# One layer of a GLA, stick-breaking and memory-attention hybrid on 8 cores: the GLA state laid out as diagonal blocks for the last stage

**Profile.** One profiled execution on the slowest core, in us unless ns is written; L12 is line 12 of the kernel. 1 busy time (PEld: TensorE's weight loads), 2 busy tenths in 40 slices (PEclk: granted clock), 3 DMA queues, 4 the chain that ended last, 5 costly groups with the idle time before them and its releaser, 6 DMA issues. The chain is left out here.

```text
span 394.1 us, 7039 instructions; the slowest of 8 cores (389.5 to 394.1 us)
## 1 busy us (share of the span) xinstructions
PE 363.2 (92%) x2828; PEld 349.8 (89%) x2828; DVE 273.9 (69%) x473; ACT 214.5 (54%) x383; POOL 31.4 (8%) x57
## 2 busy tenths in 40 slices
PE   2989999997899999999999999999697999979992
PEld 2989999987899999999999999999687899966881
DVE  2667998755978767785876768778465877527456
ACT  3477898734654454445445465364758777315301
POOL 8500000025300000000000000000120000000002
PEclk9999999999999999999999999999999999999898
DMA  7888760015030020303002032423087686700002
GB/s 196 230 262 274 247 198 2 0 35 189 5 107 2 3 106 2 108 0 108 2 7 102 2 106 74 142 91 124 0 294 240 226 308 169 261 0 2 0 0 106
DMA packets 7105, 42.66 MB, mean 108 GB/s; under 512 B 913, under 2 KB 1186, under 8 KB 2594
## 3 DMA queue, kind: packets, MB, share of 16 engines
q1 hardware_dynamic: 6642, 41.18, 32.3%
q10 hardware_dynamic: 432, 1.05, 0.7%
HBM read 41.18 MB, written 1.05 MB: 107 GB/s over the span
## 5 line engine op out<-in xcount | busy, mean ns | idle before, releaser
L825 ACT ACTIVATE beta<-zs 128x512 f32<-128x512 f32 x32 | 19.2, 598 | 57.9 <-PE zs L1092 55.3
L971 DVE TENSOR_TENSOR wT_lo<-tb,wT_hi 128x512 fp32r<-128x512 f32 x32 | 22.1, 691 | 31.3 <-ACT wT_hi L854 30.9
L961 DVE TENSOR_TENSOR_SCAN prod<-keep,carry 128x256 f32<-128x256 f32 x56 | 38.9, 736 | 0.0
L854 ACT ACTIVATE wT_hi<-tb 128x512 fp32r<-128x512 f32 x32 | 19.2, 598 | 31.5 <-PE tb L1102 31.3
L1487 PE MATMUL mt<-kd_hi,x_hi 128*128 128x256 f32 x112 | 31.6, 282 | 2.8 <-DVE kd_lo L1370 1.8
L1076 PE MATMUL k_ps<-wvka_hi,x_hi 128*128 128x272 f32 x112 | 33.4, 298 | 0.3 <-PEq L91 0.3
L1076 PE MATMUL k_ps<-wvka_lo,x_hi 128*128 128x272 f32 x112 | 32.4, 289 | 0.0
L1076 PE MATMUL k_ps<-wvka_hi,x_lo 128*128 128x272 f32 x112 | 32.3, 288 | 0.0
L1076 PE MATMUL kt_ps<-x_hi,wk_hi 128*128 128x256 f32 x112 | 32.2, 287 | 0.0
L1076 PE MATMUL v_ps<-wvka_hi,x_hi 128*128 128x256 f32 x112 | 32.0, 286 | 0.0
L1076 PE MATMUL kt_ps<-x_lo,wk_hi 128*128 128x256 f32 x112 | 31.8, 284 | 0.0
(11 more groups left out here) (323 smaller groups left out, 1233.5 us busy)
## 6 DMA issues: line engine op xcount, KB each, us to landing
x_raw<-in_xT SPq DMA_DIRECT2D x7, 1024.0 KB, 5.8
x_raw<-in_x_pre SPq DMA_DIRECT2D x7, 1024.0 KB, 6.8
x_raw<-in_w_gate SPq DMA_DIRECT2D x4, 1024.0 KB, 5.6
wo_raw<-in_w_out SPq DMA_DIRECT2D x4, 1024.0 KB, 10.2
x_raw<-in_w_vka SPq DMA_DIRECT2D x2, 1056.0 KB, 6.8
x_raw<-in_x_gk SPq DMA_DIRECT2D x4, 512.0 KB, 7.5
x_raw<-in_w_own SPq DMA_DIRECT2D x2, 1024.0 KB, 9.9
x_raw<-in_w_gv SPq DMA_DIRECT2D x2, 1024.0 KB, 8.5
```

Source lines behind the costliest of these rows:

```text
L825: nc.scalar.activation(beta[:, s], z, ACT.Sigmoid, scale=SCALE)
L854: nc.scalar.activation(wT[0][:, n % 2], tb[:, :].rearrange("p (i t q) -> p i t q", i=2, t=TILES), ACT.Copy).then_inc(wt_rounded, 1)
L961: last = nc.vector.tensor_tensor_scan(prod[:, s, t, 0:OWN][:, ::-1], k, k, 1.0 if j == 0 else before[:, t, :], ALU.mult, ALU.bypass)
L971: nc.vector.tensor_tensor(wT[1][:, n % 2], tb[:, :].rearrange("p (i t q) -> p i t q", i=2, t=TILES), wT[0][:, n % 2].bitcast(F32), ALU.sub ...
```

**Timings so far.**

| | us |
|---|---|
| time, median of 3 runs | 395.68 (395.56 to 396.58) |
| time of the profiled execution | 395.8 |
| its span, slowest core (core 0) | 394.1 |
| spans of the 8 cores | 389.5 to 394.1 |
| TensorE (matmul) busy | 363.2 (92%) |
| VectorE busy | 273.9 (69%) |
| ScalarE busy | 214.5 (54%) |
| GpSimd busy | 31.4 (8%) |

**Reference program.**

```python
proj = x @ w_in                     # gla q, k, v, gate, decay; stick-breaking q, k, v, gate; memory q, gate
def step(S, inp):                   # S: (B, 4 heads, 64, 128), GLA state
    qb, kb, vb, gb = inp
    G = jnp.cumsum(gb, axis=2)
    o_inter = jnp.einsum('bhck,bhkv->bhcv', qb * jnp.exp(G), S)
    ...                             # A = decayed causal q k^T
    o_intra = jnp.einsum('bhij,bhjv->bhiv', A, vb)
    k_dec = kb * jnp.exp(G_last[:, :, None, :] - G)
    S = jnp.exp(G_last)[..., None] * S + jnp.einsum('bhck,bhcv->bhkv', k_dec, vb)
    return S, o_inter + o_intra
o_gla = rms_norm_per_head(o_gla) * gla_nw
y = concat(o_gla * silu(g_gla), o_sb * silu(g_sb), o_mem * silu(g_mem)) @ w_out
x = layer_norm(ALPHA * x + y)
```

**Change tried.** The state moves out of its own tensor into the words of `k_all` that held the keys of pairs 4 and 5: 128 rows, 2 tiles, 2 pairs of heads, 256 columns. GpSimd fills them with zeros when `decay_keys(5)` has read them. The even head of a pair stands in rows 0 to 63 and columns 0 to 127, the odd one in rows 64 to 127 and columns 128 to 255. `attend` then has one product of 128 rows and 256 columns for each pair of heads, in place of two of 64 rows and 128 columns, and behind them the four products of `att` with `gv`, with no semaphore between. `update_state` has four operations of 64 rows in place of two of 128.

```diff
--- before.py
+++ after.py
@@ -1163,7 +1163,7 @@
             weighted_sum(NUNIT - 1)
 
 
-def gla_prefix(nc, ins, x_hi, x_lo, x_words, wk, k_all, ga_all, ident, later, ones, w2, low_0, k_ps, state, gate, gv, mem_out, o_sb, w_raw, loads):
+def gla_prefix(nc, ins, x_hi, x_lo, x_words, wk, k_all, ga_all, ident, later, ones, w2, low_0, k_ps, gate, gv, mem_out, o_sb, w_raw, loads):
 
 
 
@@ -1177,6 +1177,7 @@
         sem = lambda n: ctx.enter_context(nc.semaphore(n))
         X_AT = lambda p: (NPRE + len(GATE_COLS) + 1 + p) % 2
         K_READ = 2 * D // (2 * HW)
+        state = state_of(k_all)
         x_raw = [x_words[:, X_AT(n), 0:2 * D].rearrange("p (i d) -> p i d", d=D) for n in range(2)]
         own_hi, own_lo = x_hi[:, X_OWN], x_lo[:, X_OWN]
         g_hi, g_lo = own_parts(x_hi), own_parts(x_lo)
@@ -1214,7 +1215,7 @@
         mt_taken = [sem("mt_taken_act"), sem("mt_taken_dve")]
         later_loaded = sem("later_loaded")
         w_rounded, w_split = sem("wo_early_rounded"), sem("wo_early_split")
-        s_ready, s_done = sem("gs_ready"), sem("gs_done")
+        s_ready, s_done, state_set = sem("gs_ready"), sem("gs_done"), sem("state_set")
         v1_ready, v1_taken = sem("v1_ready"), sem("v1_taken")
         mem_turned, ahead_gated, ahead_rounded = (sem(n) for n in ("mem_turned", "ahead_gated", "ahead_rounded"))
 
@@ -1257,6 +1258,9 @@
                 cols, _ = low_columns(b)
                 nc.gpsimd.tensor_copy(low_t[HALF:HALF + RANK, cols], low_t[0:RANK, cols].bitcast(F32)).then_inc(low_copied, 1)
             pool.wait_ge(low_copied, KC // 2 - 1)
+            pool.wait_ge(kd_done, K_READ + TILES)
+            nc.gpsimd.memset(state, 0.0).then_inc(state_set, 1)
+            pool.wait_ge(state_set, 1)
 
         @block.scalar
         def _(act):
@@ -1426,11 +1430,12 @@
             dve.wait_ge(m_done, NPRE)
             for b in range(1, KC // 2, 2):
                 nc.vector.tensor_copy(mt_sb[:, 2 * b:2 * b + 2, :], mt[:, 2 * b:2 * b + 2, :]).then_inc(mt_taken[1], 1)
+            dve.wait_ge(state_set, 1)
             dve.wait_ge(s_ready, 1)
             for half in range(2):
 
                 rows = slice(half * DK, (half + 1) * DK)
-                nc.vector.tensor_copy(state[rows, 0, :, :], s_ps[rows, :, half * DV:(half + 1) * DV]).then_inc(s_done, 1)
+                nc.vector.tensor_copy(state[rows, 0, :, half * DV:(half + 1) * DV], s_ps[rows, :, half * DV:(half + 1) * DV]).then_inc(s_done, 1)
             dve.wait_ge(s_done, 2)
             dve.wait_ge(w_split, len(W_EARLY))
 
@@ -1550,6 +1555,11 @@
     return [w[:, :, :, :].rearrange("p a k c -> p (a k c)").rearrange("p (n d) -> p n d", d=D) for w in wk]
 
 
+def state_of(k_all):
+
+    return k_all[:, 2 * D // (2 * HW):][:, 0:TILES].rearrange("p n i c -> p n (i c)").rearrange("p n (a d) -> p n a d", a=PAIRS)
+
+
 def own_parts(x):
 
     return x[:, X_OWN].rearrange("p k t -> p (k t)").rearrange("p (s k t) -> p s k t", s=TILES, t=P)
@@ -1567,7 +1577,7 @@
                                    ALU.subtract)
 
 
-def finish_own(nc, ident, gate, gv, qs, att, kd, end_decay, o_sb, state, x_hi, x_lo, wk, w_raw, x_own, nw, ln_w, ln_c, out):
+def finish_own(nc, ident, gate, gv, qs, att, kd, end_decay, o_sb, k_all, x_hi, x_lo, wk, w_raw, x_own, nw, ln_w, ln_c, out):
 
 
     AHEAD = range(GLA_H, KC)
@@ -1606,7 +1617,7 @@
         turned_bank = (4, 6)
         w_rounded, w_split = sem("wo_rounded"), sem("wo_split")
         consts_set = sem("consts_set")
-        o_even, o_ready, st_ready, st_done = sem("o_even"), sem("o_ready"), sem("st_ready"), sem("st_done")
+        o_ready, st_ready, st_done = sem("o_ready"), sem("st_ready"), sem("st_done")
         squared, mean_ln, rms_done, refined, o_read = (sem(n) for n in ("squared", "mean_ln", "rms_done", "rms_refined", "o_read"))
         mt_ready, gated_done, hi_done, lo_done = (sem(n) for n in ("mt_ready", "gated_done", "hi_done", "lo_done"))
         y_ready, y_read, stats_done, aggregated, var_ln, rstd_done, dev_refined, scaled, weighted, shifted, final, out_stored = (
@@ -1684,8 +1695,10 @@
             def update_state():
                 dve.wait_ge(st_ready, 1)
                 for a in range(PAIRS):
-                    last = nc.vector.scalar_tensor_tensor(state[:, 1, a, :], state[:, 0, a, :], end_decay[:, a:a + 1],
-                                                          st_ps[:, a * DV:(a + 1) * DV], ALU.mult, ALU.add)
+                    for half in range(2):
+                        rows, cols = slice(half * DK, (half + 1) * DK), slice(half * DV, (half + 1) * DV)
+                        last = nc.vector.scalar_tensor_tensor(state[rows, 1, a, cols], state[rows, 0, a, cols], end_decay[rows, a:a + 1],
+                                                              st_ps[rows, a * DV:(a + 1) * DV], ALU.mult, ALU.add)
                 last.then_inc(st_done, 1)
 
             def split_w(first, end):
@@ -1776,16 +1789,12 @@
 
                 if s:
                     pe.wait_ge(st_done, 1)
-                for h in (0, 2, 1, 3):
-                    rows, a = head_rows(h), h // 2
-                    if h == 1:
-                        pe.wait_ge(o_even, s + 1)
-                    nc.tensor.matmul(o_bank[s][:, h * DV:(h + 1) * DV], qs[rows, s, a * P:(a + 1) * P],
-                                     state[rows, s, a, :], start=True, stop=False)
+                for a in range(PAIRS):
+                    nc.tensor.matmul(o_bank[s][:, a * 2 * DV:(a + 1) * 2 * DV], qs[:, s, a * P:(a + 1) * P], state[:, s, a, :],
+                                     start=(a == 0), stop=False, skip_group_check=True)
+                for h in range(GLA_H):
                     last = nc.tensor.matmul(o_bank[s][:, h * DV:(h + 1) * DV], att[:, s, h, :], gv[:, s, h * DV:(h + 1) * DV],
-                                            start=False, stop=True)
-                    if h == 2:
-                        last.then_inc(o_even, 1)
+                                            start=False, stop=(h == GLA_H - 1), skip_group_check=True)
                 last.then_inc(o_ready, 1)
 
             def turn_mixed(s):
@@ -1865,9 +1874,9 @@
                  *((w_raw[:, k:k + quarter], ins["w_out"][:, k:k + quarter]) for k in (4, 6, 0, 2)),
                  (nw[:, :], ins["gla_norm_w"].rearrange("o (p a) -> p (o a)", a=1)),
                  (ln_w[:, :], ins["ln_g"][0].partition_broadcast(P)), (ln_c[:, :], ins["ln_b"][0].partition_broadcast(P))]
-        gla_prefix(nc, ins, x_hi, x_lo, x_raw, wk, k_all, ga_all, ident, later, ones, w2_parts, low_0, k_ps, state, gate, gv, mem_out, o_sb, w_raw, loads)
+        gla_prefix(nc, ins, x_hi, x_lo, x_raw, wk, k_all, ga_all, ident, later, ones, w2_parts, low_0, k_ps, gate, gv, mem_out, o_sb, w_raw, loads)
         middle.close()
-        finish_own(nc, ident, gate, gv, qs, att, kd, end_decay, o_sb, state, x_hi, x_lo, wk, w_raw, x_own, nw, ln_w, ln_c, out)
+        finish_own(nc, ident, gate, gv, qs, att, kd, end_decay, o_sb, k_all, x_hi, x_lo, wk, w_raw, x_own, nw, ln_w, ln_c, out)
 
 
 def build_program(nc):
```

**After the run.** Run time went down by 0.8%.

| | before | after |
|---|---|---|
| time, median of 9 runs of each, us | 396.58 | 393.46 |
| ratio (95% interval) | | 0.992 (0.990 to 0.994) |
| span of the profiled execution, slowest core | 394.1 (core 0) | 391.8 (core 3) |
| from the first product of the last stage to the end, each core | 38.3 to 38.5 (core 0: 40.0) | 34.9 to 35.1 |

The change is faster by 0.8%, about 3.2 us.

The account below looks back on a forecast made before the run. TensorE's chain of waits from about 354 us was taken as the bound: two attends at 0.85 us save 1.7 us, less 0.1 us for small delays, so 395.68 - 1.6 = 394.1 us, range 393.3 to 395.3 us.

Parts of the forecast that it names:

- The last stage is a chain on TensorE, and what its attend blocks lose comes off the end.: From about 354 us waits lie on TensorE almost unbroken until VectorE's tail; two attends lose 1.7 us off the end.
- The att products keep their price.: In each attend, the products of att with gv were to stay at about 0.42 us each.
- Twice the columns cost hardly more: In attend, a state product of 256 columns was put at 0.457 us, against 0.415 us for 128 columns.
- The 0.75 us that was credited to merging: Per attend, four state products of 1.66 us in all go and two merged ones of 0.91 us come.
- About 0.1 us at the semaphore between even and odd heads goes.: In each attend, about 0.1 us at the semaphore was to go with its restart.
- The memset on GpSimd and the smaller updates on VectorE stay off the path.: Memset on idle GpSimd; two more VectorE state-update operations, perhaps 0.4 us, delaying weight splits that have more lead than that.
- The strongest way to a slower time: Denser products bring every slow core another low-clock stretch, taking 1.7 us back, ending near 396.9 us; slower given 0.04.

**Why the prediction was right in its direction and its range, and short in its sum.**

The main cause of the measured outcome: before, products of 64 rows (queries with the state) and of 128 rows (att with gv) alternated on TensorE, and at each of the 16 changes of rows in the two attend blocks the engine lost about 0.2 us. The change gives all these products 128 rows. With 128 rows for every product and no semaphore between even and odd heads, but the old order and the old eight products of 128 columns per block, the kernel took 391.83 us where the kernel before took 396.13 us (ratio 0.990, 0.988 to 0.993), and the block took 1.78 us in place of 3.46 us. With the 64 rows and the semaphore kept and only the order changed, the block took 2.69 us with four changes of rows and 2.49 us with two. The change itself measured a ratio of 0.992 (0.990 to 0.994).

The Trainium skill states a drain at such a place in its page "TensorEngine Tiling (Array Packing)", section "Key Properties": changing the tiling mode, and not just the tile, drains TensorE. The runs agree with it in the time lost: 0.21 us from 128 to 64 rows and 0.20 us back, between float32 products whose own time is 0.22 us.

Point by point:

- The last stage is a chain on TensorE, and what its attend blocks lose comes off the end. Right. Both blocks lost 3.46 - 1.75 = 1.71 us, 3.42 us together, and the last stage became about 3.4 us shorter on the seven cores that were at full clock in it (38.3 to 38.5 us before, 34.9 to 35.1 us after).
- "The att products keep their price." This is the step that failed, and with it the sum: 1.6 us were forecast and about 3.2 us measured. They went from 0.42 us to 0.22 us each, 4 x 0.20 = 0.80 us per block, which is nearly all of the missing half (0.85 us forecast per block, 1.71 us measured). The prediction took the 0.42 us of a product in the old order for the product's own time, since it was the same with 64 and with 128 rows. It was 0.22 us of the product and 0.20 us of the change beside it.
- "Twice the columns cost hardly more", 0.457 us against 0.415 us, so merging two state products pays. The price of the wide product was near the truth: 0.86 / 2 = 0.43 us (0.457 us came from the duration of a timeline row, which counts the overlapping end of its last product too: the four records that take 0.86 us in the chain after fill a timeline row of 1.02 us). The reason was wrong. A product of 128 columns costs 0.22 us where its neighbours have the same rows, so twice the columns cost twice the time here, and one merged product replaces two of half its price. With the state products left apart at 128 rows the block took 1.78 us, merged 1.75 us. The 0.75 us that was credited to merging came from the four changes into 64 rows.
- About 0.1 us at the semaphore between even and odd heads goes. Right in size: 0.04 us of issue and 0.07 us longer for the product behind it; 8 x 0.2 + 0.11 = 1.71 us, which is the whole loss of a block. What the semaphore costs by itself is open: where the state products were grouped, the step over it to the other 64 rows, with no change of the number of rows, cost 0.31 us. Either the semaphore costs 0.31 us and hides the change of rows that falls together with it, or the move to the other rows costs 0.2 us too; no run parts the two.
- The memset on GpSimd and the smaller updates on VectorE stay off the path. Right. The memset took 0.96 us more than 20 us ahead of need. The updates grew by 0.82 us, twice the 0.4 us forecast, and VectorE's lead over the transposes shrank from 4.4 us (before, core 4) to 1.9 us (after, core 3), mostly because TensorE came sooner.
- The strongest way to a slower time: one more stretch at the low clock on every slow core. It did not come. In the last stage before, core 0 had such a stretch (granted clock 0.53 from 364.4 to 368 us, near the lower level of 1.2 GHz) and its stage took 40.0 us, 1.6 us more than the others, where 1.7 us had been put on it. It followed directly on the two attend blocks; no run shows whether their lost time had a part in it. After, the stage took 34.9 to 35.1 us on all eight cores, at a granted clock of 1.00 from 354 to 380 us. Over whole executions the mean granted clock was the same too, 0.99 before and after.

The range of 393.3 to 395.3 us held the 393.46 us near its lower edge, and that owed something to luck. The forecast started from 395.68 us, the median of three executions of the kernel before; nine of them had a median of 396.58 us. Taken as gains, the range reached from 0.4 to 2.4 us, and the measured gain of about 3.2 us lies outside it. The size of the gain was missed by half for the reason above.

**What to carry to other kernels.**

Read the spacing of a product from a place where its neighbours have the same number of rows, and compare: in this kernel a product of 128 columns, two records of the trace, took 0.22 us where the rows stay and 0.42 us where they change. Where products of 64 and of 128 rows stand between each other on the path, first group them by rows, which needs no new data (2 changes in place of 8 made the kernel 0.6% faster here), and if zeros for the other half can be had off the path, give all of them the full rows (0.8 to 1.0% here). Merging products is not by itself a gain when their cost follows the columns.

**What the runs showed of the hardware.**

- A change between 64 and 128 rows cost 0.20 to 0.22 us in either direction at a granted clock of 1.00, about as much as a float32 product of 128 columns itself (0.22 us, with 64 or 128 rows).
- A wait of TensorE for a semaphore that its own last product raises cost 0.31 us together with a move to the other 64 rows, and 0.31 us together with a change from 128 to 64 rows as well; what it costs alone was not measured.
- On VectorE four updates of 64 x 128 elements took 1.43 us where two of 128 x 128 took 0.61 us: half the rows did not make an operation shorter.
- The six projection products after the eight products with 64 columns of weights (`gv` with `kd`, the first of the last stage) take 1.59 us, the six after an attend block 1.39 us. This fits a like cost of 0.2 us for a change of the columns of the array; no run changed it alone, so it stays open.
